# The inner normalizations of a decoder layer: the scaling shared out anew between ScalarE, VectorE and GpSimd

## The chip, the cores and the metric

The kernel runs on one core of a Trainium2 chip. The metric is the device time of one execution in microseconds. Several executions are timed; one more is taken by the hardware profiler, and its trace gives all the rows below.

## The reference

One inference step of a hybrid decoder layer on 512 prompt tokens and 8 x 4 sample tokens (544 in all, model width 1024, float32). Only the frame matters here:

```python
def layer_norm(x, g, b):
    mu = jnp.mean(xf, axis=-1, keepdims=True)
    var = jnp.mean(jnp.square(xf - mu), axis=-1, keepdims=True)
    y = (xf - mu) * lax.rsqrt(var + LN_EPS) * g + b
...
h1 = layer_norm(ALPHA * x  + 0.5 * swiglu(x, ffn1_w1, ffn1_w3, ffn1_w2), ln1_g, ln1_b)
h2 = layer_norm(ALPHA * h1 + mixer(h1), ln2_g, ln2_b)
y  = layer_norm(ALPHA * h2 + 0.5 * swiglu(h2, ffn2_w1, ffn2_w3, ffn2_w2), ln3_g, ln3_b)
```

The mixer projects h1 with `w_in`, runs a pooling branch and a sliding-window attention, merges both by gates and projects with `w_out`. The first two normalizations are the inner ones: their result feeds a matrix product (`w_in`, `ffn2_w1`) and, times ALPHA, the next residual sum.

## The kernel before

**Layout.** Features lie on the 128 partitions, tokens along the free dimension. A width of 1024 is KD = 8 blocks; the 544 tokens are cut into two halves c = 0 and 1 of C = 272. `y[:, o, tok(c)]` is block o of half c of the running value, in float32.

**Products in three passes.** Each float32 operand is split into a rounded part (fp32r) and a remainder. TensorE sums high x high, low x high and high x low (lines 1220 to 1222), so a block costs three matmuls of 272 columns. For activations the parts are `act_hi` and `act_lo` (in the feed-forward blocks `hid_hi`, `hid_lo`), for weights `ring_hi` and `ring_lo`.

**Units.** A unit is one block of 128 output features for one half of the tokens. Its weights are loaded by SyncE into one of four `raw` slots, rounded by ScalarE (`split`, line 558), and subtracted by VectorE (`split`, line 836). TensorE's `part` waits for `lo_done` of the unit and for a free PSUM bank. Every engine's order is written out by hand; half 1 runs LAG = 2 units behind half 0. After a normalization TensorE runs units 0 to 3 of half 0, then units 0 and 1 of half 1, then unit 4 of half 0, and so on in turn. Only unit 0 of each half waits block by block for the normalized activations (`act_wait`, on `act_ready`).

**A normalization**, number l, of half c. TensorE sums the moments by products with a constant (`stats`); VectorE forms the variance and centres y (`norm_center`, lines 893 to 897); ScalarE takes the root (`norm_std`, line 579); VectorE takes the reciprocal into `stat` (line 902). Then `norm_scale` on VectorE and `norm_affine` on ScalarE run side by side. At the two inner normalizations (l = 0 and 1):

- VectorE, line 916: y = y x gamma x stat for block o, one instruction for each block; it counts `norm_done`.
- ScalarE, line 588: act_hi = round(y + beta), the bias a pointer to a column of `ln_gb`, the scale an immediate; it counts `aff_done`.
- VectorE, line 923: act_lo = (y + beta) - act_hi, two blocks behind its own scaling; it counts `act_ready`, which TensorE waits for.
- GpSimd, `add_bias`, line 487: y = y + beta, 16 instructions, after all act_lo of both halves are there; it counts `biased`. The residual sums of the next normalization (lines 969 and 1169) wait for `biased`. At the first normalization the pass stands in GpSimd's queue between the pooling windows (line 522) and the stores of lines 530 to 539.

At the last normalization (l = 2) VectorE multiplies two blocks at a time (line 912), and ScalarE makes y = y x gamma + beta in full, both scale and bias pointers (line 591).

What stands behind this in the queues: on VectorE, after `norm_scale` of half 0, the `ring_lo` splits of units 1 and 2, then `norm_center` of half 1, one more split, the reciprocal, and `norm_scale` of half 1. On ScalarE, after `norm_affine` of half 0, the splits of units 2 and 3; after that of half 1, at the first normalization, copies for the pooling and attention branches (lines 702 to 720) and then the split of unit 4.

Of the kernel before, what the change touches and what calls it, by code (L numbers as in the profile page):

```python
# [27 lines left out]
P = 128  # L28
D = 1024
KD = D // P  # L30
# [4 lines left out]
C = T // 2  # L35
# [25 lines left out]
LAG = 2  # L61
# [10 lines left out]
ALU = mybir.AluOpType  # L72
ACT = mybir.ActivationFunctionType
# [44 lines left out]
def program(nc, a, out):  # L118
    ctx = ExitStack()
    with ctx:  # L120
        def sb(name, shape, dt=F32, where=None):
            return (where or ctx).enter_context(nc.sbuf_tensor(name, shape, dt))

        def sem(name):
            return ctx.enter_context(nc.semaphore(name))


        act_hi = sb("act_hi", [P, KD, T], F32R)
        act_lo = sb("act_lo", [P, KD, T], F32R)
        y = sb("y", [P, KD, T])  # L130
# [9 lines left out]
        ln_gb = vecs[:, 0:6 * KD].rearrange("p (i k) -> p i k", i=6)  # L140
# [5 lines left out]
        stat = sb("stat", [P, 2, C])  # L146
# [80 lines left out]
        center_done = [sem(f"center_done{c}") for c in range(2)]  # L227
        rec_done = [sem(f"rec_done{c}") for c in range(2)]
        norm_done = [sem(f"norm_done{c}") for c in range(2)]
        biased = [sem(f"biased{c}") for c in range(2)]  # L230
        aff_v_done = sem("aff_v_done")
        aff_done = [sem(f"aff_done{c}") for c in range(2)]
        act_ready = [sem(f"act_ready{c}") for c in range(2)]
# [23 lines left out]
        def tok(c):  # L257
            return slice(c * C, c * C + C)
# [10 lines left out]
        def unit_kind(u):  # L269

            for base in (0, FFN2_BASE):
                if base <= u < base + FFN_UNITS:
                    return KD if (u - base) % (UP + DOWN) < UP else KF
            m = u - MIX_BASE
            return NG if m < MIX1 and is_proj(m) else KD
# [154 lines left out]
        def _(pool):  # L430
# [39 lines left out]
            def all_norm_sums(l):  # L470
                for s in range(DOWN + LAG):
                    norm_sums(l, 0, s)
                    norm_sums(l, 1, s - LAG)
# [4 lines left out]
                                 ("pool_u_sample", "cache_pool_u", BUF)):  # L478
                pool.dma_start(out[name][0, :, 0:n - DS], a[src][0, :, DS:n]).then_inc(side_stored, 16)

            def add_bias(l):

                pool.wait_ge(act_ready[1], KD * (l + 1))
                for c in range(2):
                    pool.wait_ge(act_ready[c], KD * (l + 1))
                    for o in range(KD):
                        pool.tensor_scalar(y[:, o, tok(c)], y[:, o, tok(c)], ln_gb[:, 2 * l + 1, o:o + 1], None,
                                           ALU.add).then_inc(biased[c], 1)

            all_norm_sums(0)  # L490


# [31 lines left out]
                    steps += i < g  # L524
                    src = dst

            add_bias(0)

            pool.wait_ge(att_free, freed("uout"))
            pool.dma_start(out["pool_u_prompt"][0, 0], rows_u[0:BUF, 0, :]).then_inc(side_stored, 16)  # L530
# [9 lines left out]
                                   row[b * DS:(b + 1) * DS]).then_inc(side_stored, 16)  # L540

            all_norm_sums(1)
            add_bias(1)
            all_norm_sums(2)


        @block.scalar
        def _(act):
# [33 lines left out]
            def norm_affine(l, c):  # L582

                for o in range(LAST_AFFINE if (l, c) == (2, 1) else KD):
                    bias = ln_gb[:, 2 * l + 1, o:o + 1]
                    act.wait_ge(norm_done[c], KD * l + (o if l < 2 else o // 2) + 1)
                    if l < 2:
                        act.activation(act_hi[:, o, tok(c)], y[:, o, tok(c)], ACT.Identity, bias=bias) \
                            .then_inc(aff_done[c], 1)
                    else:  # L590
                        act.activation(y[:, o, tok(c)], y[:, o, tok(c)], ACT.Identity, bias=bias,
                                       scale=ln_gb[:, 2 * l, o:o + 1]).then_inc(aff_done[c], 1)

            def through(u, c, func, at=None, scale=1.0):

# [225 lines left out]
        def _(dve):  # L821
# [78 lines left out]
            def norm_reciprocal(l, c):  # L900
                dve.wait_ge(std_done[c], l + 1)
                dve.reciprocal(stat[:, c, :], stat[:, c, :]).then_inc(rec_done[c], 1)  # L902

            def norm_scale(l, c):

                dve.wait_ge(center_done[c], l + 1)
                dve.wait_ge(rec_done[c], l + 1)
                if l == 2:
                    r = stat[:, c:c + 1, :].broadcast_to([P, 2, C])
                    for i in range(KD // 2):  # L910
                        pair = y[:, 2 * i:2 * i + 2, tok(c)]
                        dve.tensor_tensor(pair, pair, r, ALU.mult).then_inc(norm_done[c], 1)
                    return
                for o in range(KD + 2):
                    if o < KD:
                        dve.scalar_tensor_tensor(out=y[:, o, tok(c)], in0=y[:, o, tok(c)],  # L916
                                                 scalar=ln_gb[:, 2 * l, o:o + 1], in1=stat[:, c, :],
                                                 op0=ALU.mult, op1=ALU.mult).then_inc(norm_done[c], 1)
                    if o >= 2:

                        k = o - 2
                        dve.wait_ge(aff_done[c], KD * l + k + 1)
                        dve.scalar_tensor_tensor(out=act_lo[:, k, tok(c)], in0=y[:, k, tok(c)],  # L923
                                                 scalar=ln_gb[:, 2 * l + 1, k:k + 1], in1=act_hi[:, k, tok(c)],
                                                 op0=ALU.add, op1=ALU.subtract).then_inc(act_ready[c], 1)

            def turned(j):

# [10 lines left out]
            def ffn(l, base, hid_n):  # L939
                for half in range(2):  # L940
                    b = base + half * (UP + DOWN)

                    def up_step(s, u, n, kn, f=None):

                        f = s // 2 if f is None else f
                        if s % 2 == 1 and s < UP:
                            hidden(u, 0, n, f, b + s)
                        if s % 2 == 1 and s >= LAG:
                            hidden(u - LAG, 1, n - 1, f - 1, b + s - LAG)
                        if kn:  # L950
                            split(u + 2, kn, at=b + s + 2)

                    if l == 2 and half == 0:
                        norm_center(1, 1)
                        split(b + 3, KD)
                        norm_reciprocal(1, 1)
                        norm_scale(1, 1)
                    up_step(1, b + 1, hid_n, 0)
                    with dve.Fori(0, 4) as i:
                        for j in range(4):  # L960
                            s = 2 + j
                            up_step(s, i * 4 + (b + s), i * 2 + (hid_n + s // 2), KD, i * 2 + s // 2)
                    for s in range(18, UP + LAG):
                        up_step(s, b + s, hid_n + s // 2, unit_kind(b + s + 2))
                    hid_n += KF
                    b += UP
                    for s in range(DOWN + LAG):
                        if l == 2 and half == 0 and s in (0, LAG):
                            dve.wait_ge(biased[s // LAG], 2 * KD)
                        if s < DOWN:  # L970
                            residual(b + s, 0, s, 1.0 if half else ALPHA)
                            if half == 1:
                                deviation(l, 0, s)
                        if half == 1 and s == DOWN:
                            norm_center(l, 0)
                        if s >= LAG:
                            residual(b + s - LAG, 1, s - LAG, 1.0 if half else ALPHA)
                            if half == 1:
                                deviation(l, 1, s - LAG)
                            if half == 1 and s == DOWN:  # L980
                                norm_reciprocal(l, 0)
                            if half == 1 and s == DOWN + 1:
                                norm_scale(l, 0)
                            for u in splits(b, s):
                                split(u, unit_kind(u))
# [180 lines left out]
                beside(s)  # L1166
            for s in range(KD + LAG):
                if s in (0, LAG):
                    dve.wait_ge(biased[s // LAG], KD)
                if s < KD:  # L1170
                    residual(WO_BASE + s, 0, s, ALPHA)
                    deviation(1, 0, s)
                if s == KD:
                    norm_center(1, 0)
                if s >= LAG:
                    residual(WO_BASE + s - LAG, 1, s - LAG, ALPHA)
                    deviation(1, 1, s - LAG)
                    if s == KD:
                        norm_reciprocal(1, 0)
                    if s == KD + 1:  # L1180
                        norm_scale(1, 0)
                    for u in splits(WO_BASE, s):
                        split(u, unit_kind(u))
# [381 lines left out]
```

## Time and profile before

| what | value |
|---|---|
| median of 3 runs | 1151.06 us (1150.54 to 1152.31) |
| the profiled execution | 1150.81 us |
| its span, first to last instruction | 1149.0 us |
| mean granted TensorE clock | 0.996 |
| TensorE busy | 1125.8 us, 98% of the span |
| VectorE busy | 553.2 us, 48% |
| ScalarE busy | 376.0 us, 33% |
| GpSimd busy | 149.4 us, 13% |

The span is what the rows are measured in; the profiled execution is 1.8 us longer than its span. Times in a timeline count from the span's start. PE is TensorE, DVE VectorE, ACT ScalarE, POOL GpSimd. A timeline row with "x3" joins three instructions: its length runs from the start of the first to the end of the last. Instructions of one engine overlap a little, so that one starts before the one ahead of it has ended; the busy time of TensorE includes this overlap. The brackets at the end of a row give the idle time before it and what ended it.

### The profile page before, as it was taken

How to read it: one execution, taken by the hardware profiler on the slowest of the kernel's cores; microseconds unless marked ns; L12 is line 12 of the kernel's file. 1: busy time of each engine (PE TensorE's matmuls, PEld its weight loads, DVE VectorE, ACT ScalarE, POOL GpSimd, SP SyncE). 2: the span in 40 equal slices, each digit the busy share in tenths (PEclk: the TensorE clock that was granted, in tenths of full speed). 3: DMA queues.
4: the chain of work that ended last, by engine and by line, in shares of the span. 5: the costliest groups of instructions: out<-in, count | busy, mean ns of one | idle time of the engine just before them, and what ended most of it. 6: DMA issues, size and time to landing. Idle time of an engine off the chain costs nothing.

```text
span 1149.0 us, 21803 instructions
## 1 busy us (share of the span) xinstructions
PE 1125.8 (98%) x8774; PEld 1100.5 (96%) x8774; DVE 553.2 (48%) x960; ACT 376.0 (33%) x677; POOL 149.4 (13%) x171
## 2 busy tenths in 40 slices
PE   7999999999999999999999999999999999999996
PEld 7999999999999989998899999799999999999994
DVE  3443433243443475887545556944442233435346
ACT  5222222222223334375542234522231222223334
POOL 2000000000001426900000025140000000000240
PEclk9999999999999999999999999999999999999998
DMA  9322441233233143221132332232342223334102
GB/s 251 94 82 83 134 129 56 74 92 92 85 114 95 56 130 74 83 65 38 47 92 83 102 98 69 62 105 81 90 127 80 64 74 92 91 95 134 29 1 78
DMA packets 191991, 101.15 MB, mean 88 GB/s; under 512 B 15209, under 2 KB 189533, under 8 KB 191896
## 3 DMA queue, kind: packets, MB, share of 16 engines
q1 hardware_dynamic: 189712, 95.77, 29.2%
q0 software_dynamic: 2208, 4.38, 1.2%
q8 instruction: 51, 0.84, 0.3%
q14 instruction: 20, 0.16, 0.0%
HBM read 97.63 MB, written 3.68 MB: 88 GB/s over the span
## 4 chain that ended last, share of the span: by engine, by line
PE 90%; DVE 6%; ACT 2%; issue 1%; DMA 0%; SPq 0%; DVEq 0%; ACTq 0%
PE psum L1222 29%; PE psum L1220 29%; PE psum L1221 29%; DVE y L916 1%; DVE act_lo L923 1%; DVE ring_lo L836 1%; DVE y L897 1%; DVE stat L902 1%; PE psum L1423 1%; PE psum L1439 1%; DMA xin<-in_x_prompt 0%; PE psum L1456 0%; DVE y L861 0%; PE psum L1350 0%; ACT ring_hi L558 0%
## 5 line engine op out<-in xcount | busy, mean ns | idle before, releaser
L1220 PE MATMUL psum<-act_hi,ring_hi 128*128 128x272 f32 x1824 | 531.0, 291 | 6.2 <-DVE act_lo L923 3.6
L1222 PE MATMUL psum<-act_hi,ring_lo 128*128 128x272 f32 x1824 | 529.0, 290 | 0.0
L1221 PE MATMUL psum<-act_lo,ring_hi 128*128 128x272 f32 x1824 | 525.6, 288 | 0.0
L1220 PEld LDWEIGHTS psum<-act_hi,ring_hi 128*128 128x128 f32 x1824 | 344.3, 189 | 14.9 <-DVE act_lo L923 6.0
L1221 PEld LDWEIGHTS psum<-act_lo,ring_hi 128*128 128x128 f32 x1824 | 345.0, 189 | 0.0
L1222 PEld LDWEIGHTS psum<-act_hi,ring_lo 128*128 128x128 f32 x1824 | 344.0, 189 | 0.0
L836 DVE TENSOR_TENSOR ring_lo<-raw,ring_hi 128x1024 fp32r<-128x1024 f32 (+1 forms) x169 | 200.4, 1187 | 297.9 <-ACT ring_hi L558 251.6
L558 ACT ACTIVATE ring_hi<-raw 128x1024 fp32r<-128x1024 f32 (+1 forms) x169 | 171.3, 1015 | 230.3 <-PE psum L1222 230.0
L598 ACT ACTIVATE tmp_a<-psum 128x272 f32<-128x272 f32 x184 | 73.1, 397 | 419.6 <-PE psum L1222 357.8
L1220 PE MATMUL psum<-hid_hi,ring_hi 128*128 128x272 f32 x512 | 148.6, 290 | 0.0
L1221 PE MATMUL psum<-hid_lo,ring_hi 128*128 128x272 f32 x512 | 147.0, 287 | 0.0
L1222 PE MATMUL psum<-hid_hi,ring_lo 128*128 128x272 f32 x512 | 146.9, 287 | 0.0
L861 DVE SCALAR_TENSOR_TENSOR y<-y,tmp_a 128x272 f32<-128x272 f32 x80 | 37.3, 466 | 162.3 <-ACT tmp_a L598 162.3
L1221 PEld LDWEIGHTS psum<-hid_lo,ring_hi 128*128 128x128 f32 x512 | 96.4, 188 | 0.2
L462 POOL TENSOR_TENSOR fsum<-y 128x272 f32<-128x272 f32 x6 | 4.6, 773 | 707.0 <-DVE y L861 707.0
L1220 PEld LDWEIGHTS psum<-hid_hi,ring_hi 128*128 128x128 f32 x512 | 96.2, 188 | 0.3
L1222 PEld LDWEIGHTS psum<-hid_hi,ring_lo 128*128 128x128 f32 x512 | 96.4, 188 | 0.0
L848 DVE TENSOR_TENSOR tmp_v<-psum,tmp_a 128x272 f32<-128x272 f32 x88 | 38.7, 440 | 79.9 <-PE psum L1222 77.5
L1221 PE MATMUL psum<-hid_lo,ext_hi 128*128 128x272 f32 x192 | 55.4, 288 | 0.0
L1220 PE MATMUL psum<-hid_hi,ext_hi 128*128 128x272 f32 x192 | 55.2, 288 | 0.0
L1222 PE MATMUL psum<-hid_hi,ext_lo 128*128 128x272 f32 x192 | 55.2, 288 | 0.0
L462 POOL TENSOR_TENSOR fsum<-fsum,y 128x272 f32<-128x272 f32 x30 | 32.0, 1066 | 88.7 <-DVE y L861 88.7
(185 smaller groups left out, 1167.1 us busy)
## 6 DMA issues: line engine op xcount, KB each, us to landing
raw<-in_ffn_w SPq DMA_DIRECT2D x175, 256.0 KB, 3.2
raw<-in_ffn_w SPq DMA_DIRECT2D x32, 512.0 KB, 4.0
raw<-in_w_in SPq DMA_DIRECT2D x52, 256.0 KB, 3.3
ext_raw<-in_ffn_w SPq DMA_DIRECT2D x32, 192.0 KB, 4.1
raw<-in_w_out SPq DMA_DIRECT2D x16, 256.0 KB, 3.2
raw<-in_w_pool_out SPq DMA_DIRECT2D x16, 128.0 KB, 2.3
raw<-in_w_attn_out SPq DMA_DIRECT2D x16, 128.0 KB, 2.8
xin<-in_x_prompt SPq DMA_DIRECT2D x6, 256.0 KB, 5.1
```

The lines of the kernel that those rows point to most:

```text
L462: pool.tensor_tensor(fsum[:, c, :], first, y[:, o, tok(c)], ALU.add).then_inc(fsum_done[c], 1)
L558: ins = act.activation(ring_hi[:, s, 0:n, :], raw[:, r, 0:n, :], ACT.Copy)
L598: act.activation(tmp_a[:, c, :], psum[:, bank_of(u if at is None else at, c), 0:C], func, scale=scale) \
L836: ins = dve.tensor_tensor(ring_lo[:, s, 0:n, :], raw[:, r, 0:n, :], ring_hi[:, s, 0:n, :], ALU.subtract)
L848: dve.tensor_tensor(tmp_v[:, c, :], psum[:, bank_of(at, c), 0:C], tmp_a[:, c, :], ALU.mult) \
L861: dve.scalar_tensor_tensor(out=y[:, o, tok(c)], in0=y[:, o, tok(c)], scalar=factor, in1=tmp_a[:, c, :], op0=ALU.mult, op1=ALU.add).then_in ...
L897: ins = dve.tensor_tensor(half, half, mean, ALU.subtract)
L902: dve.reciprocal(stat[:, c, :], stat[:, c, :]).then_inc(rec_done[c], 1)
L916: dve.scalar_tensor_tensor(out=y[:, o, tok(c)], in0=y[:, o, tok(c)], scalar=ln_gb[:, 2 * l, o:o + 1], in1=stat[:, c, :], op0=ALU.mult, op1 ...
L1220: pe.matmul(o, weights(s, k, True), x_hi[:, k, tok(c)], start=k == 0, stop=False)
L1221: pe.matmul(o, weights(s, k, True), x_lo[:, k, tok(c)], start=False, stop=False)
L1222: ins = pe.matmul(o, weights(s, k, False), x_hi[:, k, tok(c)], start=False, stop=k == kn - 1)
```

## The change

At the inner normalizations VectorE multiplies y by `stat` alone, two blocks at a time, as it already does at the last one. ScalarE makes two passes over each block, both with gamma as scale and beta as bias: the rounded `act_hi`, and then y itself in full, in place. VectorE subtracts act_hi from the finished y, two blocks at a time, after ScalarE has finished both blocks. GpSimd's `add_bias` and its counter go; the residuals wait for `aff_done`.

```diff
-            def add_bias(l):
-
-                pool.wait_ge(act_ready[1], KD * (l + 1))
-                for c in range(2):
-                    pool.wait_ge(act_ready[c], KD * (l + 1))
-                    for o in range(KD):
-                        pool.tensor_scalar(y[:, o, tok(c)], y[:, o, tok(c)], ln_gb[:, 2 * l + 1, o:o + 1], None,
-                                           ALU.add).then_inc(biased[c], 1)
...
-            add_bias(0)
...
-            add_bias(1)
...
             def norm_affine(l, c):
 
                 for o in range(LAST_AFFINE if (l, c) == (2, 1) else KD):
-                    bias = ln_gb[:, 2 * l + 1, o:o + 1]
+                    bias, scale = ln_gb[:, 2 * l + 1, o:o + 1], ln_gb[:, 2 * l, o:o + 1]
                     act.wait_ge(norm_done[c], KD * l + (o if l < 2 else o // 2) + 1)
                     if l < 2:
-                        act.activation(act_hi[:, o, tok(c)], y[:, o, tok(c)], ACT.Identity, bias=bias) \
-                            .then_inc(aff_done[c], 1)
-                    else:
-                        act.activation(y[:, o, tok(c)], y[:, o, tok(c)], ACT.Identity, bias=bias,
-                                       scale=ln_gb[:, 2 * l, o:o + 1]).then_inc(aff_done[c], 1)
+                        act.activation(act_hi[:, o, tok(c)], y[:, o, tok(c)], ACT.Identity, bias=bias, scale=scale)
+                    act.activation(y[:, o, tok(c)], y[:, o, tok(c)], ACT.Identity, bias=bias, scale=scale) \
+                        .then_inc(aff_done[c], 1)
...
-                for o in range(KD + 2):
-                    if o < KD:
-                        dve.scalar_tensor_tensor(out=y[:, o, tok(c)], in0=y[:, o, tok(c)],
-                                                 scalar=ln_gb[:, 2 * l, o:o + 1], in1=stat[:, c, :],
-                                                 op0=ALU.mult, op1=ALU.mult).then_inc(norm_done[c], 1)
-                    if o >= 2:
-
-                        k = o - 2
-                        dve.wait_ge(aff_done[c], KD * l + k + 1)
-                        dve.scalar_tensor_tensor(out=act_lo[:, k, tok(c)], in0=y[:, k, tok(c)],
-                                                 scalar=ln_gb[:, 2 * l + 1, k:k + 1], in1=act_hi[:, k, tok(c)],
-                                                 op0=ALU.add, op1=ALU.subtract).then_inc(act_ready[c], 1)
+                r = stat[:, c:c + 1, :].broadcast_to([P, 2, C])
+                for i in range(KD // 2 + 1):
+                    if i < KD // 2:
+                        pair = y[:, 2 * i:2 * i + 2, tok(c)]
+                        dve.tensor_tensor(pair, pair, r, ALU.mult).then_inc(norm_done[c], 2)
+                    if i:
+
+                        pair = slice(2 * i - 2, 2 * i)
+                        dve.wait_ge(aff_done[c], KD * l + 2 * i)
+                        dve.tensor_tensor(act_lo[:, pair, tok(c)], y[:, pair, tok(c)], act_hi[:, pair, tok(c)],
+                                          ALU.subtract).then_inc(act_ready[c], 2)
...
-                            dve.wait_ge(biased[s // LAG], 2 * KD)
+                            dve.wait_ge(aff_done[s // LAG], 2 * KD)
...
-                    dve.wait_ge(biased[s // LAG], KD)
+                    dve.wait_ge(aff_done[s // LAG], KD)
```

## Rows read from the trace of the kernel before

**Rows 1.** The page's first part: busy us, share of the span, instructions

```profile
PE 1125.8 (98%) x8774; PEld 1100.5 (96%) x8774; DVE 553.2 (48%) x960; ACT 376.0 (33%) x677; POOL 149.4 (13%) x171
```

**Rows 2.** Two stretches: length, busy us by engine, granted clock, DMA share, GB/s

```profile
447.00:700.00 253.00, 252.20 (x1985) 241.49 (x1984) 157.44 (x312) 108.39 (x220) 56.07 (x64) 1.00 0.27 77
...
760.00:1110.00 350.00, 350.00 (x2787) 349.84 (x2786) 133.66 (x221) 90.88 (x146) 17.18 (x18) 1.00 0.29 83
```

**Rows 3.** VectorE's timeline, first inner normalization: start, length, line, operation, idle before

```profile
416.98 1.32 DVE L916 SCALAR_TENSOR_TENSOR y<-y,vecs,stat 128x272 f32<-128x272 f32 x3
...
422.34 1.32 DVE L923 SCALAR_TENSOR_TENSOR act_lo<-y,vecs,act_hi 128x272 fp32r<-128x272 f32 x3
...
423.58 2.35 DVE L836 TENSOR_TENSOR ring_lo<-raw,ring_hi 128x1024 fp32r<-128x1024 f32 x2
...
432.63 1.33 DVE L916 SCALAR_TENSOR_TENSOR y<-y,vecs,stat 128x272 f32<-128x272 f32 x3
...
438.00 1.32 DVE L923 SCALAR_TENSOR_TENSOR act_lo<-y,vecs,act_hi 128x272 fp32r<-128x272 f32 x3
```

**Rows 4.** Timeline of TensorE, the same normalization

```profile
418.86 0.36 PE L1220 MATMUL psum<-act_hi,ring_hi 128*128 128x272 f32 x1 [0.55 <-DVE act_lo L923]
...
424.85 0.40 PE L1220 MATMUL psum<-act_hi,ring_hi 128*128 128x272 f32 x1 [0.49 <-DVE ring_lo L836]
...
435.31 0.29 PE L1220 MATMUL psum<-act_hi,ring_hi 128*128 128x272 f32 x1
...
439.86 0.29 PE L1220 MATMUL psum<-act_hi,ring_hi 128*128 128x272 f32 x1
...
443.66 0.39 PE L1220 MATMUL psum<-act_hi,ring_hi 128*128 128x272 f32 x1 [0.64 <-DVE ring_lo L836]
```

**Rows 5.** Timeline of ScalarE, the same normalization

```profile
417.51 1.35 ACT L588 ACTIVATE act_hi<-y,vecs 128x272 fp32r<-128x272 f32 x3
...
422.88 1.99 ACT L558 ACTIVATE ring_hi<-raw 128x1024 fp32r<-128x1024 f32 x2
...
438.55 0.74 ACT L720 ACTIVATE line<-psum 128x120 f32<-128x120 f32 x4
...
440.79 1.14 ACT L558 ACTIVATE ring_hi<-raw 128x1024 fp32r<-128x1024 f32 x1
```

**Rows 6.** Timeline of the last normalization, VectorE and then ScalarE

```profile
1128.76 2.62 DVE L912 TENSOR_TENSOR y<-y,stat 128x544 f32<-128x544 f32 x4
...
1129.51 4.15 ACT L591 ACTIVATE y<-y,vecs 128x272 f32<-128x272 f32 x8 [0.21 <-DVE y L912]
...
1133.57 0.51 ACT L579 ACTIVATE stat<-stat,mean_w 128x272 f32<-128x272 f32 x1
```

**Rows 7.** Groups by line and shape: count, busy us, mean ns, idle before

```profile
L749 ACT ACTIVATE p<-psum,vecs 128x544 f32<-128x544 f32 x4 | 2.9, 716 | 2.0 <-PE psum L1402 2.0
...
L751 ACT ACTIVATE pz_hi<-psum,vecs 128x544 fp32r<-128x544 f32 x4 | 2.9, 715 | 0.0
...
L912 DVE TENSOR_TENSOR y<-y,stat 128x544 f32<-128x544 f32 x8 | 5.3, 719 | 0.1
```

**Rows 8.** Timeline, second inner normalization, VectorE and then TensorE

```profile
734.46 1.33 DVE L916 SCALAR_TENSOR_TENSOR y<-y,vecs,stat 128x272 f32<-128x272 f32 x3
...
741.68 0.29 PE L1220 MATMUL psum<-act_hi,ring_hi 128*128 128x272 f32 x1
...
744.79 0.40 PE L1220 MATMUL psum<-act_hi,ring_hi 128*128 128x272 f32 x1
```

**Rows 9.** Around GpSimd's bias pass: VectorE's timeline, then that stretch's engine busy times

```profile
457.55 1.95 DVE L836 TENSOR_TENSOR ring_lo<-raw,ring_hi 128x1024 fp32r<-128x1024 f32 x1 [1.79 <-ACT ring_hi L558]
...
458.40:477.20 18.80, 18.80 (x153) 18.65 (x153) 15.55 (x31) 5.36 (x10) 18.80 (x18) 1.00 0.29 85
```

**Rows 10.** Stretches in which VectorE scales half 0, columns as in rows 2

```profile
416.98:423.66 6.68, 5.06 (x25) 3.19 (x23) 6.68 (x18) 5.05 (x10) 4.09 (x6) 1.00 0.82 244
...
718.81:725.49 6.68, 5.61 (x22) 3.97 (x21) 6.68 (x18) 5.05 (x10) 0.00 (x0) 0.77 0.01 1
```

More of the change, by code:

```diff
@@ L229, in program @@
         norm_done = [sem(f"norm_done{c}") for c in range(2)]
-        biased = [sem(f"biased{c}") for c in range(2)]
         aff_v_done = sem("aff_v_done")
```

## Prediction

> **What bounds the kernel now.** I began with the page's first part: TensorE is busy for 1125.8 of 1149.0 us, VectorE for half of the span, ScalarE for a third, GpSimd for an eighth [rows 1]. A change that relieves VectorE and GpSimd can therefore pay only where TensorE stands still. The table of long stretches says where that is not: in 253 us of mixer TensorE idles 0.8 us, in 350 us of the second feed-forward block nothing [rows 2]. So nothing makes up later for time that TensorE loses, and VectorE time saved there buys nothing.
>
> The inner normalizations are where it does stand still. In the first one VectorE starts scaling token half 0 at S = 416.98 and finishes its last act_lo at 422.34 + 1.32 = 423.66, that is S + 6.68: sixteen instructions at 0.41 us without a gap [rows 3]. TensorE takes the first block as soon as its act_lo exists (418.86), and cannot start unit 1 until VectorE has also made ring_lo (424.85) [rows 4]. Half 1 repeats this: scaling starts at T = 432.63, the last act_lo lands at 439.32 [rows 3], and TensorE passes to the next unit at 439.86, 0.54 us after it [rows 4]. ScalarE only follows, 1.35 us for three passes, and then waits for VectorE at each further block [rows 5]. The stage's limit is VectorE, and TensorE hangs on it.
>
> **What the change costs in this stage.** VectorE gives up 16 instructions of 0.41 us for each half and gets eight over two blocks. The last normalization already has that form: four L912 in 2.62 us, each 0.719 us long [rows 6, 7], so one starts every (2.62 - 0.72) / 3 = 0.633 us. The subtraction has the same shape; I take the same price, since no wider row is nearer. Alone, VectorE would need 8 x 0.633 + 0.09 = 5.15 us, 1.5 us less than now.
>
> ScalarE goes from 8 passes to 16, both with pointers for scale and bias. That form stands in the last normalization too: eight L591 from 1129.51 until the next instruction at 1133.57 [rows 6], so 4.06 / 8 = 0.5075 us each, and 4.15 - 7 x 0.5075 = 0.60 us for one from start to end. The present L588, with an immediate scale, starts every (1.35 - 0.52) / 2 = 0.415 us, if one pass lasts the 0.52 us that follow from three in 1.35 us with such a step [rows 5]. Does the rounded output of the new L588 cost like L591 or like the old L588? Below, 0.415; above, 0.5075. The nearest pair with two output kinds is L749 and L751, both with a scale pointer: 716 ns in full, 715 ns rounded [rows 7]. Rounding costs nothing, the pointer form does; I take 0.5075 for all sixteen.
>
> The Trainium skill, "ScalarE: Activation LUTs", section "What ACT_TABLE_LOAD costs", speaks against the change here: each per-partition pointer operand adds about 93 ns to a pass, and passes that follow each other overlap by about as much. By that rule the estimate is 186 + 0.833 x 272 + 2 x 93 = 599 ns a pass and 0.506 us a step; with one pointer it would be 0.413 us. The trace agrees (0.60 and 0.5075), and the sum is the same by either.
>
> Now the chain. ScalarE starts 0.75 us after VectorE (1129.51 - 1128.76 [rows 6]). The act_lo of pair k (0 to 3) waits for pass 4k + 3 counted from 0, so it is ready at 0.75 + (4k + 3) x 0.5075 + 0.60 + 0.03 + 0.72 after the start (0.03 being the wake, 0.75 less 0.72): 3.62, 5.65, 7.68 and 9.71 us. ScalarE never starves: pair 2 is multiplied behind the subtraction of pair 0, by 3.62 + 0.633 = 4.25, and is wanted at 0.75 + 8 x 0.5075 = 4.81. So the last act_lo comes at 9.71 where it came at 6.68: **3.03 us later**, and ScalarE, not VectorE, is the limit.
>
> Behind VectorE's last wait stand the two ring_lo splits, then the centring of half 1. All this runs back to back on VectorE from 423.58 to 432.63 (its two splits start the list [rows 3]), so the whole delay is handed on. Unit 1 moves from 424.85 to 427.88 and T from 432.63 to 435.66. ScalarE's own queue has two splits behind the passes, now at 422.88 [rows 5], then at S + 0.75 + 16 x 0.5075 = 425.85; the first ends near 426.9, and VectorE wants it at 426.6 + 1.1 = 427.7. That costs nothing.
>
> Half 1: its last act_lo lands at 435.66 + 9.71 = 445.37. Then come 0.54 us as now, and one more block, since a pair arrives at once: 3 matmuls of 350.00 / 2787 us [rows 2] = 0.38 us. TensorE passes to unit 1 at 446.29 instead of 439.86, and ends it 8 x 0.377 = 3.0 us later, at 449.3. Unit 4 needs a split that ScalarE makes behind 2.24 us of copies (438.55 to 440.79 [rows 5]) and that reaches TensorE 2.87 us on (443.66 [rows 4]). ScalarE is free at 435.66 + 8.87 = 444.53, so unit 4 starts at 444.53 + 2.24 + 2.87 = 449.6 instead of 443.66: **+6.0 us** for the first normalization.
>
> The second has the same VectorE chain: T = 734.46 becomes 737.49, the last act_lo comes at 747.20, TensorE passes on at 748.12 instead of 741.68, ends that unit at 751.1, and unit 4, now at 744.79 [rows 8], starts there: **+6.3 us**.
>
> **The rest.** GpSimd's bias passes go. While the first ran, TensorE was busy 18.80 of 18.80 us, VectorE 15.55 [rows 9]; a split just as it began took 1.95 us where one in a pair takes about 1.2 [rows 3, 9]. The gain lies between nothing (TensorE is full) and about 0.75 us for each of two passes (one stretched split uncovered); I take nothing. Its stores come some 19 us earlier beneath a busy TensorE: nothing. The Trainium skill, "GPSIMD Engine Reference", table of specifications, says that GpSimd shares its SBUF interfaces with VectorE and that VectorE instructions with two SBUF inputs contend. By that rule VectorE gets faster here; the row's stretched split agrees, but it is not what TensorE waits for. The residuals that waited for `biased` wait for ScalarE's counter instead, which is full some 200 us (first) or a whole up projection (second) earlier: nothing, under the stretches of rows 2.
>
> TensorE's clock is the last term. While half 0 was scaled it was granted in full in the first normalization and at 0.77 of full speed in the second [rows 10]; (1 - 0.77) / 0.5 x 6.68 = 3.1 us at the lower of its levels (1.2 and 2.4 GHz), after TensorE had idled in short gaps. The gaps get longer. In half 0 such a phase is covered: the four units of half 0 are through at 435.31 + 3.03 = 438.3, act_lo arrives 1.0 us later, 439.3. In half 1 it is on the path: the last two blocks (0.75 us more) and up to 3.1 us of the next unit at half speed (1.5 us more), so 0 to 2.3 us in each of two places. Of the four places of now one shows it; I take 1.0 us in sum.
>
> Sum: 6.0 + 6.3 + 1.0 = 13.3 us on the profiled execution's 1150.81 (span 1149.0 and 1.8 around it), which gives 1164.1; the median of the runs is 0.25 above that execution, so **1164.4 us**, 1.2% slower.
>
> **Rivals.** *The clock falls in every place* (0.13): 12.3 + 4.6 = 16.9, so 1168.0. For it: longer gaps; against: three of four places kept the full clock. *The rounded pass keeps its old price* (0.08): half of the sixteen steps drop by 0.0925, 0.74 us less in each of four halves, so 1161.4. Against it stands the 715 beside 716 ns. *VectorE gets time back from GpSimd on the path* (0.04): 1.5 us less, 1162.9. *The delay is not handed on from half 0 to half 1* (0.06): 3.0 and 3.3 us remain, 1158.4 with the clock term. For it nothing: VectorE has no gap there.
>
> *Faster* (0.03): ScalarE keeps up and VectorE stays the limit. The last act_lo is ready at 2.10 + 15 a for a step a; that is no later than 6.68 only if a is 0.305 us or less. Then VectorE's 5.15 us would decide, 1.5 us less in four halves: 1145. The fastest step of this tile in my rows is 0.415, so ScalarE would have to beat even its one-pointer pass by a quarter. *Nothing to measure* (0.02): a step near 0.305, or a part of the change that isn't on this path after all. The forecast itself has 0.64.
>
> Within 0.2% (2.3 us) of 1151 counts as the same: that is about what this kernel's runs can tell. Slower therefore has 0.95, same 0.02, faster 0.03. The range from 1160 to 1168 takes in the forecast and the first three rivals, and leaves out 0.11.
>
> **What would show it.** In the changed kernel: sixteen ScalarE passes in a row without a gap, 0.51 us apart, in each half; VectorE waiting for ScalarE before each subtraction, the pairs' act_lo about 2.0 us apart; TensorE in four bursts of two blocks; half 1 of the first normalization scaled from about 435.7; unit 4 at about 449.6 and, in the second, some 12 us late. I am wrong if ScalarE waits for VectorE within a half, if the passes come at 0.42 us or faster, or if TensorE's four stalls are no longer than now.

## The result and the profile after

The changed kernel takes 1166.48 us (median, 1165.82 to 1167.40) where the kernel before takes 1151.68 in the same comparison (1150.54 to 1152.31): 14.8 us more, ratio 1.0131 with a 95% interval of 1.0119 to 1.0143. The forecast was 1164.4 in a range from 1160 to 1168. Of all the executions timed for this document two, both of the kernel with one pass below, took 6220 us; its ratio leaves them out, and what held them is not known.

The page's first part of the changed kernel answers to [rows 1]: VectorE 4.5 us less busy, GpSimd 36.7 us less, ScalarE 17.2 us more, and a span 15.7 us longer in which TensorE is busy for only 5.2 us more. The rest is TensorE waiting.

```profile
PE 1131.0 (97%) x8774; PEld 1106.9 (95%) x8774; DVE 548.7 (47%) x928; ACT 393.2 (34%) x709; POOL 112.7 (10%) x139
```

VectorE's timeline of the changed kernel, first inner normalization (columns as in [rows 3]):

```profile
418.27 1.35 DVE L904 TENSOR_TENSOR y<-y,stat 128x544 f32<-128x544 f32 x2
...
421.25 0.72 DVE L909 TENSOR_TENSOR act_lo<-y,act_hi 128x544 fp32r<-128x544 f32 x1 [1.63 <-ACT y L577]
...
427.31 0.73 DVE L909 TENSOR_TENSOR act_lo<-y,act_hi 128x544 fp32r<-128x544 f32 x1 [1.29 <-ACT y L577]
...
427.95 2.35 DVE L822 TENSOR_TENSOR ring_lo<-raw,ring_hi 128x1024 fp32r<-128x1024 f32 x2
...
437.03 1.36 DVE L904 TENSOR_TENSOR y<-y,stat 128x544 f32<-128x544 f32 x2
...
446.09 0.73 DVE L909 TENSOR_TENSOR act_lo<-y,act_hi 128x544 fp32r<-128x544 f32 x1 [1.29 <-ACT y L577]
```

Scaling starts at S = 418.27. VectorE has two pairs multiplied after 1.35 us and then waits 1.63 us for ScalarE, and 1.29 us before the last pair. Its last act_lo ends at 427.31 + 0.73 = 428.04, that is S + 9.77, where [rows 3] give S + 6.68. Behind it come the two ring_lo splits, and half 1 starts at 437.03, S + 18.76 instead of S + 15.65. Half 1 ends with act_lo at 446.82, 9.79 us after its own start.

ScalarE's timeline of the changed kernel, the same stretch (for [rows 5]):

```profile
419.02 0.61 ACT L576 ACTIVATE act_hi<-y,vecs 128x272 fp32r<-128x272 f32 x1 [0.21 <-DVE y L904]
...
419.54 0.60 ACT L577 ACTIVATE y<-y,vecs 128x272 f32<-128x272 f32 x1
...
426.61 0.60 ACT L577 ACTIVATE y<-y,vecs 128x272 f32<-128x272 f32 x1
...
427.11 2.00 ACT L546 ACTIVATE ring_hi<-raw 128x1024 fp32r<-128x1024 f32 x2
```

Sixteen passes fill the 8.09 us from 419.02 to 427.11 without a gap: 0.506 us each, alternately rounded (L576) and in full (L577), both 0.60 us long. ScalarE sets the pace; VectorE has become the one that waits.

TensorE's timeline of the changed kernel, first normalization, and the last row from the second (for [rows 4] and [rows 8]):

```profile
422.12 0.36 PE L1205 MATMUL psum<-act_hi,ring_hi 128*128 128x272 f32 x1 [2.53 <-DVE act_lo L909]
...
446.87 0.59 PE L1205 MATMUL psum<-act_hi,ring_hi 128*128 128x272 f32 x1 [0.29 <-DVE act_lo L909]
...
448.39 0.43 PE L1205 MATMUL psum<-act_hi,ring_hi 128*128 128x272 f32 x1
...
452.77 0.29 PE L1205 MATMUL psum<-act_hi,ring_hi 128*128 128x272 f32 x1
...
757.29 0.29 PE L1205 MATMUL psum<-act_hi,ring_hi 128*128 128x272 f32 x1
```

In half 0 the first block starts after 2.53 us of idling instead of 0.55. In half 1 the last pair starts at 446.87, at once behind its act_lo, but a matmul now lasts 0.43 us where it lasted 0.29, and unit 1, begun at 448.39, ends only at 452.77, when unit 4 starts. That is the clock, as the table of stretches shows (length, busy time by engine, then granted clock, as in [rows 10]): 0.61 over the end of half 1 of the first normalization, 1.00 over that of the second.

```profile
446.82:452.77 5.95, 5.90 (x30) 5.90 (x31) 1.65 (x1) 2.80 (x8) 3.28 (x2) 0.61 0.01 3
...
756.37:760.29 3.92, 3.86 (x30) 3.86 (x31) 2.45 (x6) 1.75 (x3) 0.00 (x0) 1.00 0.01 2
```

To compare stretches without the scatter of the input loads, I measure from the start of half 0's scaling in one normalization to that in the next. Before, these starts are 416.98, 718.81 and 1128.76 [rows 3, 6, 10]; VectorE's timeline of the changed kernel has the first above and the other two here:

```profile
727.83 1.35 DVE L904 TENSOR_TENSOR y<-y,stat 128x544 f32<-128x544 f32 x2
...
1144.18 2.62 DVE L898 TENSOR_TENSOR y<-y,stat 128x544 f32<-128x544 f32 x4
```

So the stretch from the first to the second normalization grew from 301.83 to 309.56 us (+7.7), that from the second to the last from 409.95 to 416.35 (+6.4). The 14.1 us are the change's. Of the span's 15.7 us another 1.3 lie ahead of the first normalization (418.27 against 416.98) and 0.3 behind the last; the kernel that only drops GpSimd's pass, below, starts at 418.57 and costs nothing, and the kernels of the table below start anywhere from 416.56 to 418.57, so I take that 1.3 as scatter from one execution to the next.

### The profile page after: what moved, and what is told of

Same layout as the page of the kernel before. It is cut to its first block, busy times and chain, and to the rows that moved or that the text cites. A ratio compares the mean times of both kernels' runs of the same rounds, so it can differ in the third digit from the quotient of the medians.

```text
span 1164.7 us, 21785 instructions
## 1 busy us (share of the span) xinstructions
PE 1131.0 (97%) x8774; PEld 1106.9 (95%) x8774; DVE 548.7 (47%) x928; ACT 393.2 (34%) x709; POOL 112.7 (10%) x139
## 4 chain that ended last, share of the span: by engine, by line
PE 90%; DVE 4%; ACT 4%; issue 1%; DMA 0%; SPq 0%; DVEq 0%; ACTq 0%
PE psum L1207 29%; PE psum L1205 29%; PE psum L1206 28%; ACT act_hi L576 1%; ACT y L577 1%; DVE ring_lo L822 1%; DVE y L883 1%; DVE stat L888 1%; PE psum L1408 1%; PE psum L1424 1%; DMA xin<-in_x_prompt 0%; PE psum L1335 0%; PE psum L1441 0%; DVE y L847 0%; ACT ring_hi L546 0%
## 5 line engine op out<-in xcount | busy, mean ns | idle before, releaser
L842 DVE TENSOR_TENSOR hid_lo<-tmp_v,hid_hi 128x272 f32 (+1 forms) x88 | 39.0, 443 | 8.7
```

The lines of the kernel that those rows point to most:

```text
L842: dve.tensor_tensor(lo, v, hi, ALU.subtract).then_inc(hid_done[c], 1)
```

## The experiments

**The theory**: ScalarE's sixteen two-pointer passes set the last act_lo, 3 us late; VectorE hands the delay of half 0 on to half 1; TensorE's clock adds about 1.5 us where it falls in half 1. **The rivals**: the waiting for pairs is the cost (act_lo comes two blocks at a time); the clock is most of it; the delay of half 0 is taken up and half 1 carries all; the end of GpSimd's pass gives or hides something.

All were timed beside the kernel before. The starts of half 0's scaling are read from VectorE's timeline of the one profiled execution of each kernel; the last two columns are the stretches' growth over the kernel before. So the ratios have an interval and the stretches have none.

| kernel | median us (before) | ratio, 95% interval | starts of scaling us | first to second | second to last |
|---|---|---|---|---|---|
| changed | 1166.48 (1151.68) | 1.0131, 1.0119 to 1.0143 | 418.27, 727.83, 1144.18 | +7.7 | +6.4 |
| only half 0 | 1157.26 (1151.74) | 1.0048, 1.0034 to 1.0061 | 416.56, 721.47, 1134.58 | +3.1 | +3.2 |
| only half 1 | 1160.32 (1151.74) | 1.0068, 1.0055 to 1.0082 | 417.64, 723.63, 1139.01 | +4.2 | +5.4 |
| only half 1, matmuls added | 1158.47 (1151.72) | 1.0058, 1.0044 to 1.0072 | 417.25, 722.19, 1135.47 | +3.1 | +3.3 |
| one pass | 1152.35 (1151.74) | 1.0002, 0.9992 to 1.0012 | 417.16, 718.88, 1129.49 | -0.1 | +0.7 |
| immediate scale | 1158.33 (1151.43) | 1.0057, 1.0043 to 1.0070 | 417.41, 722.48, 1135.88 | +3.2 | +3.5 |
| single subtractions | 1165.95 (1151.74) | 1.0119, 1.0103 to 1.0134 | 417.95, 725.47, 1142.98 | +5.7 | +7.6 |
| the same, matmuls added | 1164.58 (1151.72) | 1.0106, 1.0091 to 1.0122 | 417.97, 727.10, 1142.42 | +7.3 | +5.4 |
| changed, matmuls added | 1164.27 (1151.43) | 1.0110, 1.0094 to 1.0125 | 418.27, 726.34, 1142.69 | +6.2 | +6.4 |
| no GpSimd bias | 1151.95 (1151.43) | 0.9999, 0.9990 to 1.0008 | 418.57, 720.37, 1130.13 | 0.0 | -0.2 |
| division by count | 1150.73 (1151.43) | 0.9993, 0.9984 to 1.0002 | 417.47, 718.43, 1127.76 | -0.9 | -0.6 |
| the same again | 1150.35 (1151.72) | 0.9986, 0.9977 to 0.9995 | 417.18, 718.14, 1127.45 | -0.9 | -0.6 |

### One half at a time

From the kernel before, with the new form for one half (`NEW_HALF` 0 or 1), the old form and GpSimd's pass for the other:

```diff
-                    if l < 2:
+                    if l < 2 and c == NEW_HALF:
+                        scale = ln_gb[:, 2 * l, o:o + 1]
+                        act.activation(act_hi[:, o, tok(c)], y[:, o, tok(c)], ACT.Identity, bias=bias, scale=scale)
+                        act.activation(y[:, o, tok(c)], y[:, o, tok(c)], ACT.Identity, bias=bias, scale=scale) \
+                            .then_inc(aff_done[c], 1)
+                    elif l < 2:
...
-                for c in range(2):
+                for c in (1 - NEW_HALF,):
...
```

> Half 0 of both inner normalizations takes the new form, half 1 keeps the old one (GpSimd adds beta there). If ScalarE's sixteen passes make half 0 3.0 us late and VectorE hands that on to half 1, each normalization costs 3.0 us: 1157.8 us beside 1151.7 for the kernel before. If half 1 takes up the delay, or if all the cost lies in half 1: 1151.7. If TensorE's clock is most of the cost: 1153 to 1154, since half 0's low clock is covered.

> The mirror: only half 1 has the new form. ScalarE's passes make it 3.0 us late, and a pair at the end adds up to 0.4: 3.0 and 3.3 us for the two normalizations, 1158.0, or 1159.6 if TensorE's clock falls in one half 1 as in the changed kernel (1.6 us). If the delay of half 0 were not handed on, this half alone would carry the whole 14.8 us: 1166.

Half 0 alone costs 5.5 us by the medians and 3.1 + 3.2 by the stretches. VectorE's timeline with only half 0 in the new form:

```profile
416.56 1.35 DVE L925 TENSOR_TENSOR y<-y,stat 128x544 f32<-128x544 f32 x2
...
435.31 1.33 DVE L934 SCALAR_TENSOR_TENSOR y<-y,vecs,stat 128x272 f32<-128x272 f32 x3
```

Half 1 starts 18.75 us after half 0, as in the changed kernel, though nothing of half 1 was changed. The delay is handed on in full; the rival that half 1 takes it up is out.

TensorE's clock fell in this kernel's half 0 too, to 0.77 and 0.71 in the mean over its scaling in the two normalizations, as the table of stretches shows. Both stretches still grew by no more than the shift of 3.1 us, to within 0.1: a fall there is covered.

```profile
416.56:426.32 9.76, 5.56 (x22) 3.92 (x20) 5.52 (x10) 9.44 (x18) 4.11 (x6) 0.77 0.74 220
...
721.47:731.24 9.77, 6.04 (x22) 4.30 (x20) 5.53 (x10) 9.45 (x18) 0.00 (x0) 0.71 0.00 0
```

Half 1 alone costs 8.6 us by the medians, more than the 6.3 of the passes and 0.7 more than I had allowed with one fall of the clock (1159.6). Its profiled execution was the slowest of five, 1161.51 us where the others took 1158.16 to 1160.60, and its stretches give 9.6. The table of stretches of this kernel, over the end of half 1 in both normalizations:

```profile
443.10:447.50 4.40, 4.35 (x22) 4.35 (x23) 1.06 (x1) 2.81 (x8) 1.72 (x2) 0.59 0.02 4
...
749.08:754.00 4.92, 4.86 (x21) 4.86 (x22) 2.77 (x6) 1.74 (x3) 4.81 (x5) 0.51 0.00 0
```

The clock is low in both (0.59 and 0.51), where I had allowed for one; what it was in the other four executions no trace shows. Whether this is the difference, the added matmuls below tell.

### Fewer or cheaper passes

One pass: ScalarE makes only act_hi.

```diff
                     if l < 2:
-                        act.activation(act_hi[:, o, tok(c)], y[:, o, tok(c)], ACT.Identity, bias=bias, scale=scale)
+                        act.activation(act_hi[:, o, tok(c)], y[:, o, tok(c)], ACT.Identity, bias=bias, scale=scale) \
+                            .then_inc(aff_done[c], 1)
+                        continue
```

> The changed kernel with ScalarE's second pass left out at the inner normalizations: y stays without gamma and beta there, so act_lo and the residual are other values. VectorE still multiplies and subtracts in pairs and waits for both blocks of a pair. By the ScalarE theory the last act_lo comes 6.4 us after the start of the scaling instead of 9.7 (6.7 in the kernel before): 1151.3 us. If the waiting for pairs is the cost, the time stays above 1160.

VectorE's timeline with one pass:

```profile
417.16 1.35 DVE L906 TENSOR_TENSOR y<-y,stat 128x544 f32<-128x544 f32 x2
...
423.02 0.73 DVE L911 TENSOR_TENSOR act_lo<-y,act_hi 128x544 fp32r<-128x544 f32 x1 [0.54 <-ACT act_hi L576]
```

The last act_lo ends at 423.75, 6.59 us after the start (6.4 expected, 6.68 before). The time is that of the kernel before (ratio 0.9992 to 1.0012), although act_lo still comes in pairs. The waiting for pairs is not the cost; the second pass is. The 0.7 us in this kernel's second stretch go with a lower clock there (0.84 while half 1 is scaled).

Immediate scale: the same sixteen passes with one pointer less.

```diff
-                    bias, scale = ln_gb[:, 2 * l + 1, o:o + 1], ln_gb[:, 2 * l, o:o + 1]
+                    bias, scale = ln_gb[:, 2 * l + 1, o:o + 1], ln_gb[:, 2 * l, o:o + 1] if l == 2 else 1.0
```

> The changed kernel with the immediate scale 1.0 in place of the pointer to gamma in all ScalarE passes of the inner normalizations (gamma is left out there). The count of passes and the order stay. By the ScalarE theory a pass starts every 0.415 instead of 0.506 us, the last act_lo comes at 8.25 instead of 9.7 us, and 1.5 us are saved in each of four halves: 1160.6 us, or 1159 if TensorE's low clock goes too. If pairs or the clock are the cost, 1166.5 stays.

ScalarE's timeline with the immediate scale, the first three of sixteen:

```profile
418.16 0.52 ACT L576 ACTIVATE act_hi<-y,vecs 128x272 fp32r<-128x272 f32 x1 [0.21 <-DVE y L904]
...
418.59 0.51 ACT L577 ACTIVATE y<-y,vecs 128x272 f32<-128x272 f32 x1
...
419.00 0.51 ACT L576 ACTIVATE act_hi<-y,vecs 128x272 fp32r<-128x272 f32 x1
```

A pass starts every 0.41 us, and of the 14.8 us over the kernel before 6.9 are left. With the clock's share out (below) the changed kernel's stretches are +6.2 and +6.4. By the expectation the last act_lo comes 1.46 us earlier in each half (8.25 instead of 9.71), so 2.9 us less in each stretch; that gives 3.3 and 3.5, and 3.2 and 3.5 were measured. The lower of my two figures, 1159, was the near one.

### Subtraction block by block

```diff
-                        pair = slice(2 * i - 2, 2 * i)
-                        dve.wait_ge(aff_done[c], KD * l + 2 * i)
-                        dve.tensor_tensor(act_lo[:, pair, tok(c)], y[:, pair, tok(c)], act_hi[:, pair, tok(c)],
-                                          ALU.subtract).then_inc(act_ready[c], 2)
+                        for k in (2 * i - 2, 2 * i - 1):
+                            dve.wait_ge(aff_done[c], KD * l + k + 1)
+                            dve.tensor_tensor(act_lo[:, k, tok(c)], y[:, k, tok(c)], act_hi[:, k, tok(c)],
+                                              ALU.subtract).then_inc(act_ready[c], 1)
```

> The changed kernel, but VectorE subtracts block by block, each as soon as ScalarE has finished that block. By the ScalarE theory the last act_lo comes 9.4 instead of 9.7 us after the start and TensorE has one block instead of two behind it: 1.2 to 1.9 us less than the changed kernel, 1164.6 to 1165.3. If arrival in pairs is most of the cost: 1158 or less.

Only 0.5 us came back, less than the 1.2 to 1.9 worked out and within the noise (the two ratios' intervals overlap), and nowhere near what the rival needs. Its first stretch is 2.0 us shorter than the changed kernel's, its second 1.2 us longer. The table of stretches over the end of its second half 1:

```profile
753.30:758.20 4.90, 4.90 (x22) 4.84 (x22) 3.12 (x8) 1.74 (x3) 0.00 (x0) 0.50 0.00 2
```

Clock 0.50 there; in the changed kernel that place had 1.00 and the first normalization 0.61. The fall has moved from one normalization to the other.

### TensorE kept busy in half 1's waits

```diff
...
+                if warm:
+                    for _ in range(7):
+                        pe.matmul(psum[:, bank, 0:C], weights(s, 0, True), x_hi[:, 0, tok(0)], start=True, stop=True)
                 for k in range(kn):
...
+                    if warm and k in (1, 3, 5):
+                        for _ in range(6):
+                            pe.matmul(o, weights(s, k, True), x_hi[:, k, tok(c)], start=False, stop=False)
...
```

`warm` is set for unit 0 of half 1 after both inner normalizations. The other two kernels differ in how many matmuls they add, and where, as their expectations say.

> The changed kernel with matmuls added on TensorE while it waits in half 1 of both inner normalizations: seven on half 0's activations before the first block, six that repeat a product after blocks 1, 3 and 5 (the repeats are summed in, so unit 0 of half 1 holds other values). They fit into the waits (0.75 of 1.25 us). If the clock in half 1 costs 1.6 us in the changed kernel and the rest is ScalarE's passes: 1164.9 us. If the clock is most of the cost: 1160 or less. If the clock does not depend on what TensorE does in the waits, or the matmuls delay the products: 1166.5 or more.

> Only half 1 in the new form, with matmuls added in its waits (eleven before the first block, six that repeat a product after blocks 1, 3 and 5, other values in unit 0 of half 1). Without them the two stretches were 4.2 and 5.4 us over the kernel before, where the passes alone should give 3.0 and 3.3. If the clock is the difference: 3.0 and 3.3, 1158.0 us. If not: 1160.3 stays.

> The changed kernel with subtraction block by block and with matmuls added in half 1's waits (seven before the first block, four that repeat a product after each of blocks 0 to 6, so unit 0 of half 1 holds other values). Subtraction by block alone gained less than worked out, and its second normalization shows low clock until half 1 is through. If that is the clock, the two stretches from scaling to scaling come out at about 5.7 and 5.8 us over the kernel before, 1163.3 us. If the single subtractions themselves cost: the second stretch stays at 7.5.

In the changed kernel the first stretch falls from +7.7 to +6.2 and the second stays at +6.4, as it had full clock already. By the medians the excess over the kernel before falls from 14.8 to 12.8 us. The table of stretches of the kernel with matmuls added, over the end of half 1 in the first normalization, and then TensorE's timeline where unit 4 starts:

```profile
446.82:451.00 4.18, 4.03 (x30) 3.81 (x30) 1.53 (x2) 2.86 (x9) 2.19 (x2) 1.00 0.00 0
...
451.18 0.40 PE L1208 MATMUL psum<-act_hi,ring_hi 128*128 128x272 f32 x1 [0.27 <-DVE ring_lo L822]
```

With only half 1 in the new form the two stretches fall from +4.2 and +5.4 to +3.1 and +3.3, where the passes alone were worked out as 3.0 and 3.3. By the medians 1.8 us come back. So the clock was the difference there; the stretches make it look larger (3.2 us), because this kernel's profiled execution was the fastest of five and the other's the slowest. For each half and normalization 3.1 to 3.3 us is the price of the passes, by the kernels with half 0 and with half 1 changed.

With single subtractions the second stretch falls from +7.6 to +5.4 (5.8 expected), the first rises from +5.7 to +7.3. That rise is my edit's doing: TensorE's timeline has it run through without a gap, its unit 0 of half 1 still at work 2.3 us after VectorE's last act_lo (445.38 + 0.44), so that the added matmuls did not fit into the waits there.

```profile
445.38 0.44 DVE L909 TENSOR_TENSOR act_lo<-y,act_hi 128x272 fp32r<-128x272 f32 x1 [0.57 <-ACT y L577]
...
448.15 0.29 PE L1208 MATMUL psum<-act_hi,ring_hi 128*128 128x272 f32 x1
```

For the first normalization this kernel says nothing; the second agrees with the clock.

### GpSimd's pass

The kernel before without `add_bias`, the residuals waiting for `aff_done`:

```diff
...
-            add_bias(0)
...
-            add_bias(1)
...
-                            dve.wait_ge(biased[s // LAG], 2 * KD)
+                            dve.wait_ge(aff_done[s // LAG], 2 * KD)
...
```

> The kernel before without GpSimd's bias passes (beta is left out of the residual after the inner normalizations; the residual waits for ScalarE's counter). My prediction took the relief as nothing: 1151.7 us, within 0.5. If VectorE gets time back on the path, as the shared interfaces of GpSimd would let one think: about 1150.2.

1151.95 beside 1151.43 us, ratio 0.9990 to 1.0008, both stretches unchanged within 0.2 us. 36 us of GpSimd work were worth nothing that these runs can tell; the 1150.2 of the other expectation (ratio 0.9987) lies outside the interval.

VectorE's timeline, two rows of the kernel before and then two of this one, also shows what the long split of [rows 9] was:

```profile
463.44 1.27 DVE L836 TENSOR_TENSOR ring_lo<-raw,ring_hi 128x1024 fp32r<-128x1024 f32 x1 [1.17 <-ACT ring_hi L558]
...
752.51 1.49 DVE L836 TENSOR_TENSOR ring_lo<-raw,ring_hi 128x1024 fp32r<-128x1024 f32 x1 [3.63 <-ACT ring_hi L558]
...
459.15 1.95 DVE L824 TENSOR_TENSOR ring_lo<-raw,ring_hi 128x1024 fp32r<-128x1024 f32 x1 [1.79 <-ACT ring_hi L546]
...
753.88 1.23 DVE L824 TENSOR_TENSOR ring_lo<-raw,ring_hi 128x1024 fp32r<-128x1024 f32 x1 [3.88 <-ACT ring_hi L546]
```

The split of 1.95 us is there without the bias pass as well. In both kernels it runs beside the last of GpSimd's pooling windows (457.10 to 458.42 before, 458.71 to 460.03 here). The next split of the kernel before, in the midst of the pass, took 1.27 us. The most that the pass cost a split is 0.26 us, at the second normalization (1.49 against 1.23).

### A division by count

From the kernel before: blocks 0 and 1 in the new form, 2 to 7 in the old one. VectorE's part:

```diff
...
+                pair = y[:, 0:NEWB, tok(c)]
+                dve.tensor_tensor(pair, pair, stat[:, c:c + 1, :].broadcast_to([P, NEWB, C]), ALU.mult) \
+                    .then_inc(norm_done[c], NEWB)
+                for o in range(NEWB, KD):
+                    dve.scalar_tensor_tensor(out=y[:, o, tok(c)], in0=y[:, o, tok(c)], ...)
+                dve.wait_ge(aff_done[c], KD * l + NEWB)
+                dve.tensor_tensor(act_lo[:, 0:NEWB, tok(c)], y[:, 0:NEWB, tok(c)], act_hi[:, 0:NEWB, tok(c)],
+                                  ALU.subtract).then_inc(act_ready[c], NEWB)
+                for k in range(NEWB, KD):
+                    dve.wait_ge(aff_done[c], KD * l + k + 1)
+                    dve.scalar_tensor_tensor(out=act_lo[:, k, tok(c)], in0=y[:, k, tok(c)], ...)
...
```

> A division by count: blocks 0 and 1 of each half take the new form (VectorE multiplies and subtracts the pair, ScalarE makes two passes), blocks 2 to 7 keep the old one, GpSimd adds beta to these six. VectorE does all its scaling first. Then VectorE needs 2 x 0.633 + 12 x 0.4125 = 6.2 us instead of 6.6, and ScalarE's 4 x 0.506 + 6 x 0.415 = 4.5 us stay beneath it: 0.4 us less in each of four halves, 1150.2 us. If any ScalarE pass with two pointers in the stage costs: 1152 or more. If pairs are the cost: 1154.

> The division by count once more, unchanged, since its 0.7 us lay within its interval while its two stretches from scaling to scaling were shorter by 0.9 and 0.6 us. If that is real: 1.5 us less than the kernel before. If it was chance: no difference.

The first comparison was too close to tell (0.9984 to 1.0002), the second gives 1.4 us less with its interval below one (0.9977 to 0.9995), and the stretches are shorter by 0.9 and 0.6 us in both. VectorE's timeline in the second run, half 0 of the first normalization:

```profile
417.18 0.72 DVE L921 TENSOR_TENSOR y<-y,stat 128x544 f32<-128x544 f32 x1
...
417.81 2.56 DVE L924 SCALAR_TENSOR_TENSOR y<-y,vecs,stat 128x272 f32<-128x272 f32 x6
...
420.29 0.72 DVE L928 TENSOR_TENSOR act_lo<-y,act_hi 128x544 fp32r<-128x544 f32 x1
...
420.92 2.56 DVE L932 SCALAR_TENSOR_TENSOR act_lo<-y,vecs,act_hi 128x272 fp32r<-128x272 f32 x6
```

No instruction waits there: VectorE is through at 423.48, S + 6.30 instead of S + 6.68, the 0.4 us of the expectation. This is the fastest of all versions tried, 0.1% below the kernel before, at the edge of what can be told.

## Why the prediction was right

**What bounds the stage** was read rightly: TensorE hung on act_lo, act_lo on VectorE, and no later stretch gave back what TensorE lost: unit 4 starts 7.8 and 6.5 us later than before, counted from the start of the scaling (452.77 and 760.29), and the stretches are 7.7 and 6.4 us longer.

**ScalarE's price**, taken from the last normalization's L591, held to 2 ns: 0.506 against 0.5075 us for a pass. The choice of the pointer price for the rounded pass was right: L576 and L577 both take 0.60 us. With the immediate scale both start every 0.41 us, the price that the rival gave to the rounded half of them. The Trainium skill ("ScalarE: Activation LUTs", section "What ACT_TABLE_LOAD costs") adds about 93 ns to a pass for each operand that is read through a pointer; the two kernels agree, 0.506 us a pass with two pointers and 0.41 with one.

**The chain** within a half was forecast as 9.71 us and measured as 9.77; the shift of half 1 as 3.03 and measured as 3.11 (18.76 less 15.65). That VectorE hands it on in full was argued from its gapless timeline, and the kernel with only half 0 changed shows it.

**The two normalizations without the clock** were forecast at +6.0 and +6.3. Measured are +6.2 (with TensorE kept busy) and +6.4. In the first, unit 4 was forecast at 449.6, which is S + 32.6. In the changed kernel it starts at S + 34.50, and with TensorE kept busy at 451.18, S + 32.91, released by the ring_lo split as forecast. In the second (S = 727.83, before 718.81), TensorE leaves unit 0 of half 1 at 757.29, 0.92 us behind the last act_lo (756.37), which is the forecast's 0.54 + 0.38, and reaches unit 4 at 760.29, S + 32.46, where S + 25.98 was before.

**The clock** was sized at 1.0 us in sum, between 0 and 2.3 for each place. It cost 1.5 in the first normalization and nothing in the second, and the falls in half 0, which other waits cover, cost nothing, as forecast. That the sum came so near is luck: with only half 1 changed the clock fell in both places, and the stretches were 1.1 and 2.1 us longer than with the matmuls added. Where it falls was not to be had from the trace of before; among the kernels here it is the first half 1, the second, both or neither. Why one and not the other stays open.

**GpSimd's relief** was taken as nothing and measured as nothing (0.9990 to 1.0008). Its upper bound of 0.75 us a pass was misread: the split of 1.95 us in [rows 9] was not the bias pass's doing, as it takes 1.95 us without that pass too, and so it was no sign of VectorE time to be had back. No sum hung on it.

The sum was thus 0.8 us short within the stretches (14.1 against 13.3), 0.5 of it the clock (1.5 against 1.0) and 0.3 the chain (12.6 against 12.3). The other 0.7 us up to the 14.8 of the medians are within the scatter of the runs. The last 0.6 of the 2.1 us between 1164.4 and 1166.48 lie in the base: the forecast counted from 1151.06, and the kernel before took 1151.68 in the comparison.

## What to carry to other kernels

Work moved off a busy engine should be priced on the engine that receives it, pass by pass and with the operands of the new form: here VectorE lost 1.1 us of busy time in each half and ScalarE gained 4.3 (4.5 and 17.2 us over four halves), and the slower of the two set the time. The row to take the price from may stand in quite another stage, as the last normalization's two-pointer pass did. Where two engines share a stage, balance by count (one pair of four moved) rather than move everything.

## What was not expected of the hardware

Where TensorE works in short bursts (in the changed kernel two blocks every 2.0 us, as from 444.85 and from 446.87), its granted clock falls now in one place, now in another, with edits that treat both places alike: over the end of half 1 it was 0.61 and 1.00 in the two normalizations of the changed kernel, 0.59 and 0.51 with only half 1 changed, 1.00 and 0.50 with single subtractions. Each fall on the path cost 1.1 to 2.2 us by the stretches with and without the added matmuls, as much as the division by count gained (1.4). Matmuls added in the waits kept it at 1.00, at the full of its two levels, in every place where they were tried.
